# A four-layer hybrid decoder step on eight cores: 2 KB weight runs, tap copies on two queues, and a new order of the odd layers

## Chip, cores and metric

One Trainium2 chip, all 8 cores, one launch. Each core takes one prompt of 2048 rows and 16 of the 128 sample sequences with 8 rows each. No core sends anything to another. The metric is the device time of the slowest core in microseconds.

## What is computed

Four layers over a residual stream of width 1024. Every layer is x <- x + post_norm(mixer(pre_norm(x))) with RMS norms. Layers 0 and 2 are even, 1 and 3 odd.

```
even:  z = h @ w_in (1024 -> 6*512): b, c, h, ga, p, gb
       yA = b * conv3(c*h) * silu(ga)
       yB = scale * (W_grp @ (mean_w(p) - p)) * silu(gb)      windows 2, 4, 8, 16
odd:   z = h @ w_in: u, v, gc, za, zb, gd
       yC = u * (tril(W_s) @ LN(v) + b) * silu(gc)            chunks of 128 rows
       g  = za * sigmoid(zb)
       yD = silu(LN(dwconv31(g))) * silu(gd)
both:  o = concat(y1, y2) @ w_out (1024 -> 1024);  x <- x + rms_norm(o) * g_post
```

conv3, conv31 and the pooling are causal and read history rows: zeros for the prompt, given states for the samples. New states go out as further outputs.

## The kernel before, in words

**Steps.** `all_steps` makes 36 steps: 4 layers, and in each nine blocks b = 0 to 8: four of 256 prompt rows, one of the 128 sample rows (b = 4), four more of 256. Steps 0 to 8 are layer 0, 9 to 17 layer 1, 18 to 26 layer 2, 27 to 35 layer 3; 13 and 31 are odd sample steps. The residual stream goes through HBM: `x_store` writes a step's tiles of 128 rows to y_p, and `x_load` reads the tile that comes six tiles later (`XT` holds six) once the store that frees its place has landed.

**Programs.** Each engine has a program written out by hand (`pe_program`, `act_program`, `dve_program`, `pool_program`, `sp_program`), in which `even(st)` and `odd(st)` list the instructions of a step in a fixed order. Semaphores (`S.name`) join them. Work is staggered: while TensorE projects step st, the output projection and post-norm of st-1 and the pre-norm of st+1 are done in between.

**TensorE.** `inproj(st, c)` (L309) is 32 matmuls of 128x128 by 256 columns for one of the parts; `v_rows` (L319) gives v with rows on partitions; `outproj(st.prev, 0 or 1)` (L339), O0 and O1, are 16 matmuls of 512 columns for each tile; `conv` (L404) is the 31-tap convolution as 128 small matmuls that read RV, a view of BIG; `h_turn` (L353) transposes HB; `stats` (L416) sums YBF and YSQ for the second layer norm; `ln_bcast` (L362) spreads its scale and mean over partitions into ML. The results of all but the last three lie in three PSUM units that go round in the order of `PESEQ`: each result waits until the one three places before it has been read (`unit_free`). The orders are

```python
PESEQ = {"even": ("p", "c", "h", "ga", "O0", "O1", "b", "gb", "mix"),
         "odd": ("za", "zb", "gc", "v", "O0", "O1", "conv", "u", "gd", "mix"),
         "odd samples": ("za", "zb", "gc", "v", "O0", "O1", "u", "gd", "conv", "mix")}
```

`ln_bcast(st.prev)` stands after the second inproj of each step.

**ScalarE, odd step:** (samples: history copy, L582) tanh of zb (L588), `ln_silu(prev)` (L521), silu of gc (L594), `pre_square(nx)` (L486, needs the tile of the next step), v scaled into DVN (L609), `post_square(prev, 0)` and `(prev, 1)` (L503), conv's result with bias (L625), its square YSQ (L629), `h_evac` (L474), the statistics (L635), silu of gd.

**VectorE, odd step:** XEB from tanh and za (L833), `ln_rows(prev)` (L685 and L687, the products with the broadcast), `y_d(prev)` (L695, second half of YB), statistics of v, `h_rows(nx)` (L662), `post_rows(prev, 0)` and `(prev, 1)` (L672, L675), the cast to YBF (L863), `gate` (L813), DG (L870), the mix (L881), first half of YB (L889).

**GpSimd:** scales for the norms (`pre` L960 and L963, `post` L971 and L974, `v_scale`, `ln_scale`), and `load_chunk(n)` (L950). A chunk is [128, 4096] float32 in HBM, 2 MB, cast by the transfer to bf16 in a slot of RING; a layer has eight (six of w_in, two of w_out), RING has 12 slots. Chunks 0 to 7 are issued at the start. Six more are issued around the end of a layer: four behind `pre(st.nx)` of its last step, each when the last step has used its slot's old chunk, and two later in the step.

**SP:** for an odd step, once XEB is there, 16 copies of 32 partitions each from XEB to BIG (L1117), the shifted rows that conv reads; then the stores and loads of tiles; gains; states. The sample history `st_d` is loaded into BIG behind conv of the step before (L1130). In the start `x_load(2)` and `(3)` wait for chunk 3 (L1143), the next two for chunk 7.

## Time and profile before

| | us |
|---|---|
| median of 3 executions | 1287.63 |
| lowest, highest | 1283.49, 1426.26 |
| profiled execution, its time | 1284.04 |
| its span on the slowest core (core 3) | 1283.0 |
| spans of the eight cores | 1270.6 to 1283.0 |
| TensorE busy (matmul) | 1117.3, 87% |
| VectorE, ScalarE, GpSimd busy | 719.3, 478.3, 174.8 |

The profile is one execution, seen on its slowest core. A row of the timeline has the start in us from the span's start, its length in us, the engine (PE TensorE, DVE VectorE, ACT ScalarE, POOL GpSimd, SPq the issue of a DMA by SyncE), the line, the operation, what it writes and reads, how many such instructions the row merges, and in brackets how long the engine was idle before it and what ended that. A DMA row is the issue, not the transfer.

### The profile page before, as it was taken

To read this page: it belongs to the slowest core of one execution; us is meant where nothing else is said; L and a number is where in the kernel's file an instruction comes from. 1 tells how busy PE (TensorE), PEld (TensorE's weight loads), DVE (VectorE), ACT (ScalarE), POOL (GpSimd) and SP (SyncE) were. 2 spreads that over 40 slices of the span, in tenths; PEclk is the share of its full clock that TensorE was granted. 3 is DMA by queue.
4 is the path that set the end of the run, shared out by engine and by line. 5 is a ranking of instruction groups with operands and counts; after the bars stand their busy time and mean duration, and the time that the engine had idled before them with its cause. 6 is when DMAs were issued, how large, how long until landed. Compare 5 with 4: busy or idle time off the path is not lost.

```text
span 1283.0 us, 28643 instructions; the slowest of 8 cores (1270.6 to 1283.0 us)
## 1 busy us (share of the span) xinstructions
PE 1117.3 (87%) x11164; PEld 860.4 (67%) x11164; DVE 719.3 (56%) x1059; ACT 478.3 (37%) x761; POOL 174.8 (14%) x388
## 2 busy tenths in 40 slices
PE   0699999999399978899888999899979998889994
PEld 0587777776277765677586777788847776667762
DVE  1466876773255553455457667777635555445554
ACT  1233334441234342444324344334333434244431
POOL 1012110110111101111201112111111111111100
PEclk9799999999699998999999999999989999899998
DMA  9946731239943436232496323222663243723221
GB/s 160 181 110 132 192 132 34 67 88 184 174 126 101 128 100 178 73 99 75 118 189 133 128 90 111 86 79 80 112 166 97 89 127 104 171 71 104 71 56 50
DMA packets 46085, 146.46 MB, mean 114 GB/s; under 512 B 10720, under 2 KB 11616, under 8 KB 41824
## 3 DMA queue, kind: packets, MB, share of 16 engines
q1 hardware_dynamic: 41056, 110.81, 28.7%
q0 software_dynamic: 4896, 33.82, 16.7%
q8 instruction: 90, 1.47, 0.5%
q14 instruction: 43, 0.35, 0.1%
HBM read 115.57 MB, written 40.50 MB: 122 GB/s over the span
## 4 chain that ended last, share of the span: by engine, by line
PE 54%; DMA 16%; DVE 11%; ACT 6%; issue 5%; SPq 5%; POOL 2%; DVEq 0%; ACTq 0%; POOLq 0%
PE U L309 35%; PE U L339 11%; DMA y_p<-XT 5%; PE U L404 5%; SPq L1117 5%; DMA BIG<-XEB 3%; DMA RING<-w_in 3%; DMA XT<-xp 2%; PE HT L353 2%; ACT BIG L521 2%; DVE YB L695 1%; DVE BIG L687 1%; DVE BIG L685 1%; DVE U L672 1%; DMA BIG<-st_d 1%
## 5 line engine op out<-in xcount | busy, mean ns | idle before, releaser
L309 PE MATMUL U<-H,RING 128*128 128x256 bf16 (+1 forms) x6336 | 683.6, 269 | 6.4 <-ACT H L474 3.3
L309 PEld LDWEIGHTS U<-H,RING 128*128 128x128 bf16 x6336 | 592.2, 99 | 75.7 <-issue 8.7
L339 PE MATMUL U<-RING,YB 128*128 128x512 bf16 x1088 | 246.9, 386 | 37.8 <-DVE YB L695 37.8
L339 PEld LDWEIGHTS U<-RING,YB 128*128 128x128 bf16 x1088 | 106.7, 99 | 171.9 <-issue 54.8
L672 DVE SCALAR_TENSOR_TENSOR U<-U,SM,GPOST 128x1024 f32<-128x1024 f32 x68 | 87.8, 1291 | 57.8 <-POOL SM L974 57.2
L404 PE MATMUL U<-BIG,WP 128*32 128x256 bf16 (+1 forms) x2304 | 72.1, 288 | 51.9 <-DMA BIG<-XEB 42.8
L960 POOL TENSOR_SCALAR SM<-SM 128x2 f32<-128x2 f32 (+1 forms) x36 | 8.4, 233 | 764.1 <-ACT HB L486 764.1
L404 PEld LDWEIGHTS U<-BIG,WP 128*32 128x32 bf16 x2304 | 63.9, 103 | 62.5 <-issue 59.1
L662 DVE SCALAR_TENSOR_TENSOR HB<-XT,SM,GPRE 128x1024 bf16<-128x1024 f32 x68 | 84.5, 1281 | 37.6 <-DMA GPRE<-norm_pre 19.6
L503 ACT ACTIVATE T<-U 128x1024 bf16<-128x1024 f32 x68 | 69.5, 1022 | 65.5 <-PE U L339 65.0
L474 ACT ACTIVATE H<-HT 128x1024 bf16<-128x1024 bf16 x68 | 69.3, 1018 | 62.7 <-PE HT L353 62.7
L486 ACT ACTIVATE HB<-XT 128x1024 bf16<-128x1024 f32 x68 | 71.0, 1045 | 51.2 <-DMA XT<-y_p 35.0
L353 PE MATMUL HT<-IDB,HB 128*128 128x128 bf16 x544 | 43.2, 224 | 50.4 <-DVE HB L662 45.9
L675 DVE TENSOR_TENSOR XT<-XT,U 128x1024 f32<-128x1024 f32 x68 | 83.0, 1221 | 7.1
L353 PEld LDWEIGHTS HT<-IDB,HB 128*128 128x128 bf16 x544 | 33.9, 99 | 60.2 <-issue 57.1
L789 DVE SCALAR_TENSOR_TENSOR T<-BIG,PAR,T 128x256 f32<-128x256 f32 (+1 forms) x144 | 56.5, 465 | 28.6 <-ACT T L551 28.6
L833 DVE SCALAR_TENSOR_TENSOR XEB<-T,U 128x1024 bf16<-128x1024 f32 (+1 forms) x18 | 21.0, 1164 | 90.9 <-ACT T L588 90.9
L319 PE MATMUL U<-RING,H 128*128 128x512 bf16 x272 | 64.4, 391 | 6.0 <-DVE T L839 6.0
L521 ACT ACTIVATE BIG<-BIG,PAR 128x256 f32<-128x256 f32 (+1 forms) x72 | 36.5, 576 | 80.0 <-DVE BIG L687 80.0
L588 ACT ACTIVATE T<-U 128x1024 f32<-128x1024 f32 (+1 forms) x18 | 17.5, 974 | 109.9 <-PE U L309 109.9
L551 ACT ACTIVATE T<-BIG,PAR 128x256 f32<-128x256 f32 (+1 forms) x72 | 29.8, 485 | 73.1 <-DVE BIG L775 73.1
L625 ACT ACTIVATE BIG<-U,PAR 128x256 f32<-128x256 f32 (+1 forms) x72 | 27.4, 463 | 68.9 <-PE U L404 68.9
(90 smaller groups left out, 873.2 us busy)
## 6 DMA issues: line engine op xcount, KB each, us to landing
y_p<-XT SPq DMA_DIRECT2D x64, 512.0 KB, 3.3
RING<-w_in POOLq DMA_DIRECT2D x24, 1024.0 KB, 19.2
XT<-y_p SPq DMA_DIRECT2D x48, 512.0 KB, 4.8
BIG<-XEB SPq DMA_DIRECT2D x256, 71.8 KB, 2.1
XT<-xp SPq DMA_DIRECT2D x16, 512.0 KB, 5.8
RING<-w_out POOLq DMA_DIRECT2D x8, 1024.0 KB, 31.3
BIG<-XEB SPq DMA_DIRECT2D x32, 152.0 KB, 3.5
GPRE<-norm_pre SPq DMA_DIRECT2D x4, 512.0 KB, 8.1
```

The source lines that it names most:

```text
L309: ins = pe.matmul(u4(st, name)[:, g, :], lhsT=RING[:, slot(st, c), k, g * 128:(g + 1) * 128], rhs=H[:, st.si % 2, k, 0:st.n], start=(k == ...
L319: ins = pe.matmul(un(st, "v")[:, ti * 512:(ti + 1) * 512], lhsT=H[:, st.si % 2, k, ti * 128:(ti + 1) * 128], rhs=RING[:, slot(st, 3), k, : ...
L339: ins = pe.matmul(un(st, name)[:, hf * 512:(hf + 1) * 512], lhsT=YB[:, k, ti * 128:(ti + 1) * 128], rhs=RING[:, slot(st, 6 + hf), k, :], s ...
L353: ins = pe.transpose(out=HT[:, k, :], in_=HB[:, ti, k * 128:(k + 1) * 128], identity=IDB[:, :])
L404: ins = pe.matmul(u4(st, "conv")[32 * j:32 * j + 32, J, :], lhsT=WP4[:, m_, q, :], rhs=rhs, start=(m_ == 0), stop=(m_ == 7), tile_position ...
L474: return a.activation(out=out, in_=in_, func=AF.Copy)
L486: a.activation(out=HB[:, ti, :], in_=XT[:, q % NX, :], func=AF.Square, scale=1.0 / 32.0, accum_out=MSP[:, ti:ti + 1]).then_inc(*S.msp.up(( ...
L503: a.activation(out=YSQ[:, :], in_=un(st, "out%d" % ti), func=AF.Square, scale=1.0 / 32.0, accum_out=MSO[:, ti:ti + 1]).then_inc(*S.mso.up( ...
L662: v.scalar_tensor_tensor(out=HB[:, ti, :], in0=XT[:, q % NX, :], scalar=RSP[:, ti:ti + 1], in1=GPRE[:, :], op0=ALU.mult, op1=ALU.mult).the ...
L672: v.scalar_tensor_tensor(out=o, in0=o, scalar=RSO[:, ti:ti + 1], in1=GPOST[:, :], op0=ALU.mult, op1=ALU.mult).then_inc(*S.og.up((st.si, ti)))
L675: v.tensor_tensor(out=x, in0=x, in1=o, op=ALU.add).then_inc(*S.xn.up((st.si, ti)))
L1117: q.dma_start(out=RV[32 * s_:32 * s_ + 32, 4 * j * st.RL:4 * (j + 1) * st.RL], in_=XEB[32 * j:32 * j + 32, s_:s_ + 4 * st.RL]).then_inc(*S ...
```

## The change

- Weights lie in HBM as [layer, part, 8, 128, 512] and a chunk is read in runs of 2 KB (512 float32, 1 KB in bf16), eight for each partition, where it was one run of 16 KB.
- `ln_bcast(st.prev)` moves from behind the second inproj to behind the first, in even and odd steps.
- Of the 16 copies XEB to BIG of a step, SP issues those of j = 0 to 2 (12); the four of j = 3 are issued from ScalarE's queue, behind `ln_silu(prev)` and ahead of silu of gc, with a semaphore of their own (`rva`) that conv and the others wait for.
- The sample history is loaded three steps ahead, cast to bf16 by GpSimd's queue, into a place of its own (`STD`); ScalarE writes it into XEB at the end of the step before.
- Odd sample steps have u ahead of O0. The last step (35) has conv between O0 and O1, the statistics ahead of u and gd, and its own `ln_bcast` ahead of the mix.
- In odd steps ScalarE does `post_square(prev, 0)`, `pre_square(nx)`, `post_square(prev, 1)`, VectorE `post_rows(prev, 0)`, `h_rows(nx)`, `post_rows(prev, 1)`, and GpSimd `post(prev, 0)`, `pre(nx)`, `post(prev, 1)`. In sample steps VectorE's `gate` goes ahead of these.
- At the end of a layer the first two chunks are issued ahead of `pre(st.nx)` (all four in an odd layer).

```diff
 PESEQ = {"even": ("p", "c", "h", "ga", "O0", "O1", "b", "gb", "mix"),
          "odd": ("za", "zb", "gc", "v", "O0", "O1", "conv", "u", "gd", "mix"),
-         "odd samples": ("za", "zb", "gc", "v", "O0", "O1", "u", "gd", "conv", "mix")}
+         "odd samples": ("za", "zb", "gc", "v", "u", "O0", "O1", "gd", "conv", "mix"),
+         "last": ("za", "zb", "gc", "v", "O0", "conv", "O1", "u", "gd", "mix")}
...
+    STD = BIG[:, 2304:3264].bitcast(BF16)
...
         def odd(st):
             inproj(st, 0)
+            ln_bcast(st.prev)
             inproj(st, 1)
-            ln_bcast(st.prev)
             inproj(st, 2)
             v_rows(st)
...
+        def sample_history(st):
+
+            a.wait_ge(*S.xe_in.at(st.si))
+            a.wait_ge(*S.rv.at(st.prev.si))
+            a.wait_ge(*S.rva.at(st.prev.si))
+            a.wait_ge(*S.gh.at(st.prev.si))
+            a.activation(out=xe_hist(st)[:, :, :, 0:30], in_=STD.rearrange("p (g s e) -> p g s e", g=4, s=16),
+                         func=AF.Copy, scale=2.0).then_inc(*S.xeh_a.up(st.si))
...
             ln_silu(st.prev)
+            a.wait_ge(*S.xe.at(st.si))
+            if st.prev.par == 0:
+                a.wait_ge(*S.px_out.at((st.prev.si, "p")))
+            elif st.kind == "s":
+                a.wait_ge(*S.yd.at(st.prev.si))
+            for s_ in range(4):
+                a.dma_start(out=BIG[:, :].bitcast(BF16)[32 * s_:32 * s_ + 32, 12 * st.RL:16 * st.RL],
+                            in_=XEB[96:128, s_:s_ + 4 * st.RL]).then_inc(*S.rva.up(st.si if s_ == 3 else (st.si, s_), 16))
...
             post_square(st.prev, 0)
-            post_square(st.prev, 1)
+            pre_square(st.nx)
+            if st.nx is not None:
+                post_square(st.prev, 1)
...
-            h_rows(st.nx)
-            post_rows(st.prev, 0)
-            post_rows(st.prev, 1)
             if st.kind == "s":
                 gate(st)
+            post_rows(st.prev, 0)
+            h_rows(st.nx)
+            if st.nx is not None:
+                post_rows(st.prev, 1)
...
-            src = w_in[l, ORDER[l % 2][c]] if c < 6 else w_out[l, c - 6]
-            p.dma_start(out=RING[:, n % NSLOT, :, :].rearrange("p k f -> p (k f)"), in_=src).then_inc(
-                *RINGS[n % NSLOT].up(n, 16))
+            src = (w_in[l, ORDER[l % 2][c]] if c < 6 else w_out[l, c - 6]).rearrange("k p f -> p k f")
+            p.dma_start(out=RING[:, n % NSLOT, :, :], in_=src).then_inc(*RINGS[n % NSLOT].up(n, 16))
...
-            pre(st.nx)
             if st.ends:
-                for c in range(4):
-                    load_chunk(n0 + c)
+                load_chunk(n0)
+                load_chunk(n0 + 1)
+            if st.par == 0:
+                pre(st.nx)
+            if st.ends:
+                load_chunk(n0 + 2)
+                load_chunk(n0 + 3)
             if st.par == 1:
                 v_scale(st)
             post(st.prev, 0)
+            if st.par == 1:
+                pre(st.nx)
             post(st.prev, 1)
...
+            if st.par == 1 and st.b == 1:
+                p.wait_ge(*S.yd.at(st.prev.prev.si) if st.prev.prev.par == 1 else S.d.at(st.prev.prev.si))
+                p.dma_start(out=STD, in_=st_d[st.i]).then_inc(*S.xe_in.up(st.si + 3, 16))
```

## Rows read from the trace of the kernel before

**Rows 1.** Busy time, share and instructions of each engine over the span (page, part 1).

```profile
PE 1117.3 (87%) x11164; PEld 860.4 (67%) x11164; DVE 719.3 (56%) x1059; ACT 478.3 (37%) x761; POOL 174.8 (14%) x388
```

**Rows 2.** Who TensorE waited for: us in total, times, longest.

```profile
PE HT L353 <- DVE HB L662: 45.9, 8, 27.2
PE U L404 <- DMA BIG<-XEB: 42.8, 6, 21.7
PE U L339 <- DVE YB L695: 37.8, 16, 8.7
PE U L404 <- ACT DVN L609: 9.1, 1, 9.1
```

**Rows 3.** Timeline, the start, GpSimd and TensorE.

```profile
1.56 3.41 POOL L950 DMA_DIRECT2D RING<-w_in  x6 [0.87 <-POOLq L110]
...
27.21 1.01 PE L353 MATMUL HT<-IDB,HB 128*128 128x128 bf16 x8 [27.21 <-DVE HB L662]
...
59.48 1.01 PE L353 MATMUL HT<-IDB,HB 128*128 128x128 bf16 x8 [11.14 <-DVE HB L662]
...
84.01 7.07 PE L339 MATMUL U<-RING,YB 128*128 128x512 bf16 x32
```

**Rows 4.** Chain that ended last, the start: from, us, what.

```profile
3.34 35.24 DMA RING<-w_in
39.03 16.32 DMA XT<-xp
```

**Rows 5.** DMA queues: packets, MB, share of 16 engines (page, part 3).

```profile
q1 hardware_dynamic: 41056, 110.81, 28.7%
q0 software_dynamic: 4896, 33.82, 16.7%
```

**Rows 6.** Timeline, first step of layer 1.

```profile
285.64 1.18 POOL L950 DMA_DIRECT2D RING<-w_in  x2
...
305.97 1.22 DVE L833 SCALAR_TENSOR_TENSOR XEB<-T,U 128x1024 bf16<-128x1024 f32 x1 [5.65 <-ACT T L588]
...
313.51 10.14 SPq L1117 DMA_DIRECT2D BIG<-XEB  x16
323.32 1.06 ACT L486 ACTIVATE HB<-XT 128x1024 bf16<-128x1024 f32 x1 [14.03 <-DMA XT<-y_p]
...
340.21 5.53 PE L404 MATMUL U<-BIG,WP 128*32 128x256 bf16 x128 [21.74 <-DMA BIG<-XEB]
```

**Rows 7.** Timeline, last step of layer 1, TensorE.

```profile
644.73 5.17 PE L404 MATMUL U<-BIG,WP 128*32 128x256 bf16 x128 [7.47 <-DMA BIG<-XEB]
```

**Rows 8.** Timeline, two steady steps of layer 1.

```profile
388.02 0.54 PE L416 MATMUL ML<-ONESB,T 128*128 128x1 bf16 x16
...
399.79 1.06 PE L362 MATMUL ML<-DG,ONESF 128*128 128x128 f32 x8
400.11 1.02 ACT L588 ACTIVATE T<-U 128x1024 f32<-128x1024 f32 x1 [6.41 <-PE U L309]
...
402.81 1.22 DVE L685 TENSOR_TENSOR BIG<-BIG,ML 128x1024 f32<-128x1024 f32 x1
...
409.24 7.07 PE L339 MATMUL U<-RING,YB 128*128 128x512 bf16 x32 [1.45 <-DVE YB L695]
...
413.17 2.48 DVE L662 SCALAR_TENSOR_TENSOR HB<-XT,SM,GPRE 128x1024 bf16<-128x1024 f32 x2
...
417.03 1.29 DVE L672 SCALAR_TENSOR_TENSOR U<-U,SM,GPOST 128x1024 f32<-128x1024 f32 x1 [1.38 <-POOL SM L974]
```

**Rows 9.** Timeline, sample step of layer 1 and the next, TensorE.

```profile
480.37 8.75 PE L339 MATMUL U<-RING,YB 128*128 128x512 bf16 x32 [3.63 <-DVE YB L695]
...
495.38 2.18 PE L404 MATMUL U<-BIG,WP 128*32 128x128 bf16 x128 [2.41 <-DMA BIG<-XEB]
...
527.87 5.35 PE L404 MATMUL U<-BIG,WP 128*32 128x256 bf16 x128 [4.54 <-DMA BIG<-XEB]
```

**Rows 10.** Timeline, the end, TensorE.

```profile
1266.13 8.48 PE L339 MATMUL U<-RING,YB 128*128 128x512 bf16 x32 [8.70 <-DVE YB L695]
```

More of the change, by code:

```diff
@@ L99, in unit_table @@
     for st in steps:
-        for name in PESEQ["even" if st.par == 0 else "odd" if st.kind == "p" else "odd samples"]:
+        for name in PESEQ["even" if st.par == 0 else "odd samples" if st.kind == "s" else "odd" if st.nx else "last"]:
             if name[0] != "O":
@@ L393, in conv @@
             pe.wait_ge(*S.rv.at(st.si))
+            pe.wait_ge(*S.rva.at(st.si))
             if st.begins:
@@ L421, in odd @@
             inproj(st, 0)
+            ln_bcast(st.prev)
             inproj(st, 1)
-            ln_bcast(st.prev)
             inproj(st, 2)
             v_rows(st)
-            outproj(st.prev, 0)
-            outproj(st.prev, 1)
-            if st.kind == "p":
+            if st.kind == "s":
+                inproj(st, 4)
+                outproj(st.prev, 0)
+                outproj(st.prev, 1)
+                inproj(st, 5)
+                conv(st)
+                h_turn(st.nx, 0)
+                stats(st)
+                h_turn(st.nx, 1)
+            elif st.nx is None:
+                outproj(st.prev, 0)
+                conv(st)
+                outproj(st.prev, 1)
+                stats(st)
+                inproj(st, 4)
+                inproj(st, 5)
+                ln_bcast(st)
+            else:
+                outproj(st.prev, 0)
+                outproj(st.prev, 1)
                 conv(st)
@@ L434, in odd @@
                 inproj(st, 5)
-            else:
-                inproj(st, 4)
-                inproj(st, 5)
-                conv(st)
-                h_turn(st.nx, 0)
-                stats(st)
-                h_turn(st.nx, 1)
             unit_free(st, "mix")
@@ L466, in pe_program @@
                 odd(st)
-        ln_bcast(steps[-1])
         outproj(steps[-1], 0)
@@ L638, in odd @@
                 gd_silu(st)
+            if st.nx is not None and st.nx.kind == "s":
+                sample_history(st.nx)
         pre_square(steps[0])
@@ L1126, in after @@
         def after(st):
-            if st.par == 1 and st.nx is not None and st.nx.kind == "s":
-                q.wait_ge(*S.pp.at((st.si, "conv")))
-                q.dma_start(out=BIG[:, 0:1920], in_=st_d[st.i]).then_inc(*S.xe_in.up(st.nx.si, 16))
             if st.par == 1 and st.kind == "s":
```

31 lines of the change are left out of this document (15 added, 16 removed).

## The prediction

> **What bounds the kernel now.** I read the page's busy times first: TensorE is busy for 1117.3 of 1283.0 us [rows 1], so at most 166 us can go as long as its own work stays, and the change takes no matmul away. The list of who waited for whom comes next, for TensorE alone [rows 2]: 45.9 us for HB, the normalised rows that it transposes, 42.8 for the copies BIG<-XEB that conv reads, 37.8 for the last half of YB (16 times), 9.1 once for DVN. These four are 136 us and are what the change can move. The timeline then gives each wait its place: the start [rows 3], the first step of layer 1 [rows 6], its last step [rows 7], a steady odd step [rows 8], the sample step with the one behind it [rows 9], and the end [rows 10]. The terms below are made against the profiled execution, 1284.04 us with a span of 1283.0; the median shown is 1287.63, 0.3% more, and the two undisturbed times lie either side of 1284, so I take no correction.
>
> **Weights in 2 KB runs.** The software queue's 4896 packets took 16.7% of 16 engines' 1283 us, 0.70 us each; those of the hardware queue took 28.7% over 41056, 0.143 us each [rows 5]. A weight packet is one partition's 16 KB read and 8 KB written. My reading of the long waits: each engine takes one packet of each queue in turn. The 16 copies of step 9 have 32 partitions each, 512 rows, 32 for each engine. They begin at 313.51 and conv starts at 340.21 [rows 6]: 26.7 us over 32 is 0.83 us a turn, a weight packet (0.70) and a copy's own 0.13. At the start, tile 0, tile 1 and the gains are 24 such turns, 20 us, and TensorE begins at 27.21 [rows 3]. The change cuts a weight packet by eight. By bytes that is 0.09 us, so a turn falls to 0.22 and 32 turns to 7 us. The other bound is the hardware queue's 0.143 us a packet: then a 2 MB chunk has 64 per engine, 9.2 us in place of 5.6, and the stream of weights is 1.6 times slower. I take the value by bytes, because that queue's packets carry 2.7 KB on average, also more than the 1 KB written here.
>
> The Trainium skill (DMA: Bandwidth & Descriptors, Queues, rings and completion order) says that an engine drains a whole packet, typically 9 to 17 descriptors, from one queue before it switches. The rows do not fit that for today's descriptors: eight or nine of 0.70 us would be some 6 us a turn, against 0.83 measured. By that rule at 9 to 17 descriptors of 0.09 us a turn after the change would be 0.8 to 1.5 us, as long as now. What it would do here is the first rival.
>
> *Start.* TensorE begins at 27.21 and stops again until 59.48 for rows 256 and on [rows 3], whose load is issued only once chunk 3 has landed (38.6) and then takes 16.3 us [rows 4]. With short turns the first begins near 15 and the second load takes about 5. But the weights' bytes are the same: 4 chunks in 35.24 us [rows 4], 8.8 each with the tiles beside them, so chunk 5 lands near 56. The last inproj of step 0 then ends near 60 and step 1, four inprojs long, reaches its first outproj near 75 to 77, where it was 84.01 [rows 3]. Chunk 7 is there by about 70. I take -8; the bounds are 0 (the weights come 10% later) and -11, the whole wait.
>
> *Step 9, first of layer 1.* Conv waited 21.74 us. Three things go. Two of the six chunks are issued 10 to 13 us before the 285.64 of now, ahead of pre(), so their 16 us of transfer are past when the copies start. Turns are short, so tile stores and loads (16 rows an engine for two tiles) take 5 us and not 18: the copies needn't stand behind x_load, and can be issued from 307.3, when XEB is done, not 313.51. And the squares of step 10 stood in front of the rows v on ScalarE and waited for their tile until 323.32 [rows 6]; now v comes first. SP's 12 issues at 0.63 us (10.14 over 16) end at 315, the copies land at 317 to 320, TensorE is there at 318.5. Next late: that landing, 2 us. With the idle gone, the clock stays at its upper level (O0 and O1 took 8.75 us behind a stall, 7.07 without one [rows 8, 9]), which I count as 2 us. -22; bounds -10 and -24.
>
> *Step 17, last of layer 1.* Conv waited 7.47 us for copies that shared the engines with four chunks [rows 7]. The chunks now come as soon as za, zb, gc and v are done, within the 15 us before outproj 0, right on top of the copies; only the short turns save it. -7; bounds +5 (turns as now) and -9.
>
> *Step 27.* The 9.1 us for DVN [rows 2] is the same queue of squares on ScalarE in layer 3. -9, bounds -4 and -11.
>
> **Layer norm broadcast behind the first projection.** In a steady odd step TensorE issues it at 399.79, after zb; ScalarE's tanh, released by zb, starts at 400.11; VectorE does XEB and only then, at 402.81, the first of the two products with the broadcast [rows 8]. So the broadcast isn't the late input, tanh is. Moved ahead of zb, its 1.06 us delays zb, tanh, XEB, both products, ScalarE's silu, YB and so the outproj, while TensorE reaches the outproj no later. The wait there, 1.45 us at 409.24, becomes 2.45: +1.0 a step (bounds 0.9 to 1.06, the row's overlap with its neighbours). Nothing in VectorE's order lets the product go first. In layer 2's first step VectorE's pool sums stand ahead of it, so there it costs nothing.
>
> **Steady odd steps, order of ScalarE and VectorE.** The two squares for the next step move behind the first post_square, and h_rows behind post_rows(0). Before, h_rows (2.48 us at 413.17) filled idle time: VectorE still sat 1.38 us before post_rows at 417.03 [rows 8]. Now v and post_square(0) come about 0.9 us earlier, but h_rows, post_rows(1) and the cast to YBF follow in one run (2.5 us, then 1.29 for the product [rows 8] and about as much for the sum, then 0.7), and the cast is what the statistics (388.02 in the step before [rows 8]) wait for. Written out against YB: post_rows(0) begins 7.2 us after it, h_rows 9.8, its first tile is there at 11.0 where conv ends at 10.95, post_rows(1) at 12.3, the cast ends at 15.45, statistics at 15.65 in place of 14.85. +0.8, bounds 0 (slack that I miss) and 2.48. The ring runs longer for every step, since the next one hangs on TensorE. Eleven steps (10, 11, 12, 15, 16, 17 and 28, 29, 30, 33, 34) at 1.8: +20, bounds 0 and +30.
>
> **Four tap copies on ScalarE's queue.** SP saves 4 x 0.63 = 2.5 us before conv. In a steady step conv follows the outproj without a wait, so this hides. ScalarE pays four issues, for which no row exists: bounds 0.35 us (none of SP's is shorter) and 0.7, about 2.5 us in all, in front of silu(gc), which outproj 1 needs 3.5 us later than outproj 0; it hides there. In the sample step it doesn't (below). Behind the sample step conv waits 4.54 us for the copies [rows 9], with 3.6 us less of outproj to cover them: 2.5 earlier there, twice, -5, bounds -2 and -8.
>
> **Sample history ahead, sample step reordered.** Before, the outproj waited 3.63 and conv 2.41 us [rows 9], and v ahead of them some 3, with the history's load and its copy at the head of the chain. Now tanh follows zb at once, XEB is done 2 us earlier and YB 3.1. u (1.8 us) moves into the gap ahead of the outproj. But O0 takes the PSUM unit of gc, and silu(gc) stands behind four copies that wait for YB of the step before: O0 starts near 480.4, as now. What is gained is u's time, conv's wait (12 issues, begun 3 us earlier) and the statistics: next step's first matmul near 498.3, 4.5 earlier. Two such steps, -9; bounds -4 and -16.
>
> **Last block.** O1 goes behind conv and fills time there, but the statistics and the products of its layer norm come later, and VectorE's order still has the mix and YB's first half ahead of the products. TensorE works without a gap up to the mix on either order, so the final wait of 8.70 us [rows 10] stays and the delay of zb comes on top: +2, bounds -5 and +4.
>
> **Sum.** -8 -22 -7 -9 -5 -9 +20 +2 = -38: 1284 - 38 = 1246 us.
>
> **Rivals.** *A, turns stay as long.* If an engine takes several 2 KB pieces in one turn, the copies wait as now: nothing at the start (0), step 9 keeps the earlier chunks and the freed v (-10), step 17 0, step 27 -5, samples -14, against +22: 1277. The 0.83 us a turn, one packet, speaks against it.
> *B, the weight stream slows.* 1 KB writes might not run at the rate of 8 KB ones. It decides at the start, where step 1's outproj needs chunk 7. At 8 us a chunk it lands by 67 to 70; at 2.3 times that, 18.4, at 150, 66 us behind 84. Without the start's 8: 1254 + 66 = 1320. It turns the sign from 114 us, 1.7 times slower, and the row-based bound above is 1.6. Later chunks have over 60 us and don't matter. For it: the packets' count; against it: even 0.143 us a packet stays under 1.7.
> *C, GpSimd builds eight times the descriptors.* Six DMAs of 128 rows took 3.41 us, 0.57 each [rows 3]; if all of it grows by eight it is 4.6. Nine of them end at 39 us and only then come the first scales: the start gains nothing (+8) and loses 2, and steps 8, 17 and 26 lose 3.5 each as post() stands behind two loads: 1266. The Trainium skill (DMA: Bandwidth & Descriptors, Anatomy of one DMA) says that many descriptors can be emitted before the cost shows; no row tells. Between 0.57 and 4.6 I take near 1.5, towards the measured row, which hides at both places.
>
> **Chances.** Forecast 0.60, A 0.16, B 0.12, C 0.12. Within a fifth or so the forecast's bounds reach past 1258, where faster by 2% ends (2% is about what a measurement of this kernel can tell from no change). Faster: 0.54 + 0.05 of A + 0.07 of C = 0.66; same: 0.24; slower, most of B: 0.10. The range goes from 1215 (a bigger start, no loss in the steady steps) to 1290 (A whole, part of B).
>
> **What would show it.** Right: some 33,000 packets in the software queue and about the same share; TensorE's first wait near 15; conv's wait in steps 9, 17 and 27 under 3 us; the wait for YB in steady steps 2.4 us where it was 1.45, and a new small wait before the statistics; steady period 37.6 for 35.8. Wrong: a first outproj later than 84 us (B), GpSimd's loads over 3 us (C), copies that land 20 us after their issue (A), or steady steps no longer than before.

## The result, and the profile after

| | before | after |
|---|---|---|
| median, us | 1283.6 | 1275.25 |
| lowest, highest | 1283.21, 1426.26 | 1274.24, 1277.6 |
| ratio, 95% interval | | 0.9937 [0.9919, 0.9955] |

The change gains 0.6%, 8 us, where 38 were forecast. Both columns are five executions each on the same chip. Some executions of every kernel here, such as the one of 1426.26, are disturbed and some per cent longer: all ratios leave them out, and e7 and e10, where half were of this kind, have no median below. The profiled execution has a span of 1275.3 on its slowest core, core 7.

The page's busy times and DMA queues (packets, MB, share of 16 engines), after, against [rows 1, 5]:

```profile
PE 1127.3 (88%) x11164; PEld 861.4 (68%) x11164; DVE 717.7 (56%) x1059; ACT 480.2 (38%) x761; POOL 195.4 (15%) x390
...
q1 hardware_dynamic: 37312, 102.89, 27.2%
q0 software_dynamic: 33856, 34.80, 21.8%
q10 hardware_dynamic: 3456, 5.95, 1.8%
```

TensorE is busy 10 us longer with the same 11,164 matmuls; 7.3 us of it are in the outprojs, part of which ran at the lower clock (below). The software queue's packets are seven times as many. It holds each DMA engine for 278 us (21.8% of 1275.3) where it was 214 (16.7% of 1283.0), 30% more for 3% more bytes. The mean packet takes 0.131 us (0.218 x 16 x 1275.3 / 33856) where the forecast by bytes had 0.09.

Who TensorE waited for, after (us in total, times, longest), against [rows 2]:

```profile
PE U L341 <- DVE YB L724: 44.4, 16, 9.7
PE HT L355 <- DVE HB L691: 40.8, 15, 13.4
PE U L407 <- DMA BIG<-XEB: 18.0, 5, 7.9
PE U L341 <- ACT T L617: 12.5, 2, 6.3
PE ML L419 <- DVE T L894: 6.5, 6, 2.6
```

The wait for the tap copies fell from 42.8 to 18.0 and the 9.1 for DVN is gone. Against that YB costs 44.4 (37.8), silu of gc 12.5 (a new line: 6.3 in each sample step) and the cast to YBF 6.5 (new). HB gave back only 5 of 45.9 although its two waits in the start fell by 13.3 (38.3 to 25.0): the other six made 7.6 us before and the other thirteen make 15.8 now.

The chain that ended last, in the start, after, against [rows 4]:

```profile
38.85 10.91 DMA XT<-xp
```

The timeline after: the start, against [rows 3]; the first step of layer 1, against [rows 6]; conv in step 27.

```profile
1.55 5.48 POOL L983 DMA_DIRECT2D RING<-w_in  x6 [0.87 <-POOLq L111]
...
13.44 1.01 PE L355 MATMUL HT<-IDB,HB 128*128 128x128 bf16 x8 [13.44 <-DVE HB L691]
...
53.90 1.01 PE L355 MATMUL HT<-IDB,HB 128*128 128x128 bf16 x8 [11.59 <-DVE HB L691]
...
79.09 7.07 PE L341 MATMUL U<-RING,YB 128*128 128x512 bf16 x32
...
285.91 3.01 SPq L1114 DMA_DIRECT2D y_p<-XT  x2
301.60 2.12 SPq L1106 DMA_DIRECT2D XT<-y_p  x2
303.98 7.70 SPq L1158 DMA_DIRECT2D BIG<-XEB  x12
...
320.37 6.48 PE L407 MATMUL U<-BIG,WP 128*32 128x256 bf16 x128 [7.92 <-DMA BIG<-XEB]
...
932.23 6.05 PE L407 MATMUL U<-BIG,WP 128*32 128x256 bf16 x128 [7.53 <-DMA BIG<-XEB]
```

The first wait is 13.44 for 27.21, but the second is still 11.59 (11.14): the rows from 256 on are loaded only behind chunk 3, which is there no earlier (their load begins at 38.85, before at 39.03), and that load takes 10.91 us (16.32), where the forecast had 5. In step 9 the tiles' store is issued at 285.91 and the load that waits for it at 301.60, 15.7 us later; conv waits 7.92 us, and 7.53 in step 27, where DVN's wait had hidden the copies before. They were close behind it: on two of the eight cores of the kernel before (0 and 7) it is the copies that end the wait in step 27, after 8.38 and 9.81 us.

The outproj of the kernel before that follows the one in [rows 8]:

```profile
445.05 7.07 PE L339 MATMUL U<-RING,YB 128*128 128x512 bf16 x32 [1.44 <-DVE YB L695]
```

The timeline after, steady steps, against [rows 8], with the broadcast, tanh and the first product; then the sample step and the one behind it, step 19 of layer 2, and the end, against [rows 9, 10]:

```profile
353.25 8.75 PE L341 MATMUL U<-RING,YB 128*128 128x512 bf16 x32 [2.74 <-DVE YB L724]
...
391.86 7.07 PE L341 MATMUL U<-RING,YB 128*128 128x512 bf16 x32 [2.35 <-DVE YB L724]
...
402.88 0.61 PE L355 MATMUL HT<-IDB,HB 128*128 128x128 bf16 x8 [0.32 <-DVE HB L691]
...
407.32 0.54 PE L419 MATMUL ML<-ONESB,T 128*128 128x1 bf16 x16 [0.33 <-DVE T L894]
...
415.59 1.06 PE L364 MATMUL ML<-DG,ONESF 128*128 128x128 f32 x8
...
420.30 1.02 ACT L603 ACTIVATE T<-U 128x1024 f32<-128x1024 f32 x1 [7.30 <-PE U L311]
...
421.50 1.22 DVE L863 SCALAR_TENSOR_TENSOR XEB<-T,U 128x1024 bf16<-128x1024 f32 x1 [5.89 <-ACT T L603]
...
423.00 1.22 DVE L714 TENSOR_TENSOR BIG<-BIG,ML 128x1024 f32<-128x1024 f32 x1
...
429.44 7.07 PE L341 MATMUL U<-RING,YB 128*128 128x512 bf16 x32 [2.35 <-DVE YB L724]
...
465.73 8.92 PE L341 MATMUL U<-RING,YB 128*128 128x512 bf16 x32 [6.27 <-ACT T L617]
...
513.27 0.61 PE L355 MATMUL HT<-IDB,HB 128*128 128x128 bf16 x8 [2.69 <-DVE HB L691]
...
697.87 0.74 PE L355 MATMUL HT<-IDB,HB 128*128 128x128 bf16 x8 [2.79 <-DVE HB L691]
...
1258.33 8.57 PE L341 MATMUL U<-RING,YB 128*128 128x512 bf16 x32 [9.65 <-DVE YB L724]
```

From 391.86 to 429.44 are 37.58 us; before, from 409.24 to 445.05, 35.81. The wait for YB is 2.35 for 1.45, HT waits 0.32 for HB and the statistics 0.33 for the cast. The product starts right behind XEB, 6.4 us after the broadcast is done (415.59 + 1.06), so the broadcast wasn't what it waited for. In four steady steps (10, 15, 28, 33) the outproj behind the wait ran 8.75 us, as at 353.25, the duration that [rows 9] shows behind a stall. The granted clock of that stretch is 0.80, the mean of a part at the lower of TensorE's two levels (1.2 GHz) and a part at the upper (2.4); of the stretch at 391.86 (7.07 us) it is 1.00. Before, all steady ones took 7.07.

**Where the 7.7 us come from.** Differences between the two profiled executions, cut at the start of a step's first outproj (step 1: 84.01 and 79.09; step 10: 373.43 and 353.25; and so on). The forecast's terms are laid on the same cuts, with +1.8 for each of the eleven steady steps and the copies behind the sample step in their stretch. One core can be some us off another in a stretch, so the last column has the same cuts with the median of all eight cores on either side (its parts needn't add up; the median span fell by 7.6):

| stretch | forecast | measured, slowest cores | median of eight cores |
|---|---|---|---|
| start | -8 | -4.9 | -3.3 |
| to step 10 (conv of step 9) | -22 | -15.3 | -16.0 |
| eight steady steps (10, 11, 15, 16, 28, 29, 33, 34) | +14.4 | +18.8 | +17.8 |
| steps 12 to 14 and 30 to 32, sample steps inside | -10.4 | -3.0 | +2.0 |
| step 17 | -5.2 | -7.8 | -6.7 |
| steps 18 to 27 | -9 | +3.0 | -2.2 |
| last step | +2 | +1.5 | +1.6 |

### The profile page after: what moved, and what is told of

Same layout as the page of the kernel before. It is cut to its first block, busy times and chain, and to the rows that moved or that the text cites. A ratio compares the mean times of both kernels' runs of the same rounds, so it can differ in the third digit from the quotient of the medians.

```text
span 1275.3 us, 28700 instructions; the slowest of 8 cores (1268.0 to 1275.3 us)
## 1 busy us (share of the span) xinstructions
PE 1127.3 (88%) x11164; PEld 861.4 (68%) x11164; DVE 717.7 (56%) x1059; ACT 480.2 (38%) x761; POOL 195.4 (15%) x390
## 3 DMA queue, kind: packets, MB, share of 16 engines
q1 hardware_dynamic: 37312, 102.89, 27.2%
q0 software_dynamic: 33856, 34.80, 21.8%
## 4 chain that ended last, share of the span: by engine, by line
PE 56%; DVE 14%; DMA 9%; issue 7%; ACT 6%; POOL 3%; ACTq 2%; SPq 2%; DVEq 0%; POOLq 0%
PE U L311 38%; PE U L341 10%; DMA y_p<-XT 3%; PE U L407 3%; DMA RING<-w_in 3%; DVE U L701 2%; PE HT L355 2%; DMA BIG<-XEB 2%; SPq L1158 2%; DVE BIG L716 2%; DVE BIG L714 2%; ACT BIG L533 2%; ACTq L611 1%; DVE HB L691 1%; DVE XT L704 1%
## 5 line engine op out<-in xcount | busy, mean ns | idle before, releaser
L311 PE MATMUL U<-H,RING 128*128 128x256 bf16 (+1 forms) x6336 | 691.4, 270 | 12.3 <-DMA RING<-w_in 5.9
L341 PE MATMUL U<-RING,YB 128*128 128x512 bf16 x1088 | 254.2, 394 | 56.9 <-DVE YB L724 44.4
L407 PE MATMUL U<-BIG,WP 128*32 128x256 bf16 (+1 forms) x2304 | 69.1, 280 | 19.0 <-DMA BIG<-XEB 18.0
L407 PEld LDWEIGHTS U<-BIG,WP 128*32 128x32 bf16 x2304 | 61.2, 100 | 29.4 <-issue 26.6
L355 PE MATMUL HT<-IDB,HB 128*128 128x128 bf16 x544 | 42.8, 223 | 42.1 <-DVE HB L691 40.8
L321 PE MATMUL U<-RING,H 128*128 128x512 bf16 x272 | 61.6, 379 | 1.1 <-DVE T L869 1.1
L1014 POOL TENSOR_SCALAR SM<-MV 128x2 f32<-128x2 f32 (+1 forms) x18 | 3.4, 190 | 335.1 <-DVE MV L882 335.1
## 6 DMA issues: line engine op xcount, KB each, us to landing
RING<-w_out POOLq DMA_DIRECT2D x8, 1024.0 KB, 38.1
```

Source lines behind the costliest of these rows:

```text
L311: ins = pe.matmul(u4(st, name)[:, g, :], lhsT=RING[:, slot(st, c), k, g * 128:(g + 1) * 128], rhs=H[:, st.si % 2, k, 0:st.n], start=(k == ...
L321: ins = pe.matmul(un(st, "v")[:, ti * 512:(ti + 1) * 512], lhsT=H[:, st.si % 2, k, ti * 128:(ti + 1) * 128], rhs=RING[:, slot(st, 3), k, : ...
L341: ins = pe.matmul(un(st, name)[:, hf * 512:(hf + 1) * 512], lhsT=YB[:, k, ti * 128:(ti + 1) * 128], rhs=RING[:, slot(st, 6 + hf), k, :], s ...
L355: ins = pe.transpose(out=HT[:, k, :], in_=HB[:, ti, k * 128:(k + 1) * 128], identity=IDB[:, :])
L407: ins = pe.matmul(u4(st, "conv")[32 * j:32 * j + 32, J, :], lhsT=WP4[:, m_, q, :], rhs=rhs, start=(m_ == 0), stop=(m_ == 7), tile_position ...
```

## The experiments

Ratios are to the kernel before on the same chip; "worth" is the difference to the change's 0.9937 times 1283.6 us, good to 3 to 5 us, for e5 to 6 and for e6 and e7 to 9. Waits are TensorE's on the slowest core of the profiled execution. "By stretches" means the cuts of the table above, medians of the eight cores, against the change. Steps 9 and 27 came out 2.8 and 5.2 us shorter even in e7, whose edit touches neither, so that much of a ratio need not come from the edit.

**1. Length of a run.** The change with 16 KB runs (e2), and the kernel before with 2, 4 and 8 KB runs alone (e3, e10, e9).

```diff
-    w_in = din("w_in", [4, 6, 128, 4096])
+    w_in = din("w_in", [4, 6, R, 128, 4096 // R])     # R = 8, 4, 2; w_out alike
...
+            src = (...).rearrange("r p f -> p r f")
```

> The changed kernel with weights read in runs of 16 KB as before; nothing else. Theory 1 (the 2 KB runs shorten the turn that a copy or a tile waits for): the start goes back to 27 us (+5 to +8), conv in step 9 waits 15 us or more where it waits 7.9, and step 17, where the chunks now come right on top of the copies, waits 10 us or more where it waits 1.1: 1295 to 1310 us. Rival (the gain comes from the earlier chunks and the freed rows v): 1270 to 1280 us.

> The kernel before with weights in 2 KB runs; nothing else. Theory 1: start -5, step 9 about -10, step 17 about -6, steady steps stay at 35.8: 1258 to 1268 us, so faster than the whole change. Rival (the runs do nothing without the earlier chunks): 1280 to 1286 us.

> The kernel before with weights in runs of 4 KB (four per partition and chunk) and nothing else changed. Theory, on the same line: a packet of 0.21 us, first wait 15.5 to 17 us, conv's wait in step 9 6 to 9 us, time 1255 to 1261, a little above the 1252 of 2 KB. Rival (turns of several short packets): first wait and conv's wait no lower than at 8 KB.

> The kernel before with weights in runs of 8 KB (two per partition and chunk) and nothing else changed. Theory: an engine takes one weight packet between two packets of another queue, so waits fall in proportion to the packet's length. 0.70 us at 16 KB and 0.131 at 2 KB give on a line 0.37 us at 8 KB. TensorE's first wait (27.2 at 16 KB, 14.1 at 2 KB) should be 19 to 21 us, conv's wait in step 9 (21.7 and 4.75) 11 to 14 us, the time 1266 to 1272. Rival: the turn is a number of packets that grows as they get shorter, or the cost sits elsewhere: then 8 KB stays at 27 and 21 us, and the time at 1282.

| run | time, ratio and interval | packet, us | first wait | conv's wait, step 9 | tile load issued to conv, step 9 | weight packets for each row, step 9 |
|---|---|---|---|---|---|---|
| 16 KB (before) | 1283.6 | 0.70 | 27.2 | 21.7 | 34.5 | 0.6 of 0.79 us |
| 8 KB (e9) | 1272.55, 0.9929 [0.9907, 0.9951] | 0.38 | 17.7 | 21.9 | 35.4 | 1.5 of 0.39 us |
| 4 KB (e10) | 0.9799 [0.9778, 0.982] | 0.21 | 14.3 | 9.1 | 24.8 | 1.9 of 0.21 us |
| 2 KB (e3) | 1252.45, 0.9789 [0.9772, 0.9806] | 0.12 | 14.1 | 4.75 | 19.3 | 2.6 of 0.11 us |
| 16 KB in the change (e2) | 1306.32, 1.0205 [1.0172, 1.0239] | | 24.5 | 23.1 | | |

The waits for the copies and at the start, kernel before with 8 KB and with 2 KB runs:

```profile
PE U L404 <- DMA BIG<-XEB: 41.5, 6, 21.9
...
PE HT L353 <- DVE HB L662: 38.6, 8, 17.7
```

```profile
PE HT L353 <- DVE HB L662: 31.3, 7, 14.1
PE U L404 <- DMA BIG<-XEB: 25.7, 8, 4.7
```

Shorter runs alone give 27 us, and taking them out of the change costs 34: they are more than the whole gain. The rest of the change lost 19 us beside them, and 26 without them (e2 against before). Rival A's time is out: the waits fell. The eight cores agree: conv's wait in step 9 is 21 to 25, 19 to 22, 7 to 9 and 4 to 7 us at 16, 8, 4 and 2 KB.

But the law of the forecast does not hold. From the tile load to conv an engine handles 16 rows of the tiles and 32 of the copies, 48 in all: 0.72, 0.74, 0.52 and 0.40 us each. The "packet" of the table is the mean over the software queue, and 800 of its packets are no weights (32 chunks of 128 rows are 4096 of 4896). The last column is the stretch of step 9 alone: the queue's time and bytes there give the length of a weight packet, and its bytes over 768 rows of the other queue give how many passed for each row. It is not one: 0.6 at 16 KB, 2.6 at 2 KB. At 8 KB 1.5 packets of 0.39 take as long as 0.6 of 0.79 or longer, which is why step 9 is no shorter there; at 2 KB 2.6 of 0.11 take 0.3 us. By the rule of the Trainium skill weighed in the prediction (DMA: Bandwidth & Descriptors, Queues, rings and completion order: 9 to 17 descriptors before the engine switches) a turn of 2 KB runs would be 1.1 us or more, an estimate from nine of 0.12; the two or three of these runs lie between that and one.

**2. The broadcast.** The change with `ln_bcast` back behind the second inproj (e1), and the kernel before with nothing but its move (e14).

```diff
             inproj(st, 0)
-            ln_bcast(st.prev)
             inproj(st, 1)
+            ln_bcast(st.prev)
```

> The changed kernel with the layer norm broadcast back behind the second inproj, in even and odd steps; nothing else. Theory 1 (the broadcast delays tanh and with it the whole chain to YB): the wait for YB falls from 2.35 to about 1.45 us in each of 12 steady steps and by 0.9 in a few others, 14 x 0.9 = 13 us, and the four outprojs that took 8.75 us at the lower clock go back to 7.07 (another 7): 1255 to 1262 us. Rival (the broadcast is hidden, the longer steps come from the new order of squares and rows alone): 1273 to 1277 us, wait for YB unchanged.

> The kernel before with nothing but the broadcast moved ahead of the second projection. The step of the prediction: +1.0 us of wait ahead of each steady outproj (1.45 becomes 2.45) in 11 steps, +11, time 1294 to 1296. Second theory: behind a wait of 2.4 us some outprojs run at the lower clock (8.75 us where 7.07), four or more of them, +7 besides: 1300 to 1303. Rival: without the new order the products have slack and the move costs nothing or less than 5 us: 1284 to 1288, so that its cost in the change comes from its meeting with the new order.

e1: 1257.24, 0.9827 [0.9801, 0.9853]: taking the move out of the change gives 14 us. e14: 1297.58, 1.0168 [1.0137, 1.0199]: putting it into the kernel before costs 22. A steady outproj in e1 and one in e14:

```profile
385.48 7.07 PE L341 MATMUL U<-RING,YB 128*128 128x512 bf16 x32 [1.45 <-DVE YB L724]
```

```profile
405.71 8.60 PE L339 MATMUL U<-RING,YB 128*128 128x512 bf16 x32 [2.34 <-DVE YB L695]
```

The wait is 1.45 us without the move and 2.34 with it, in either company, as forecast. What the forecast lacked is the duration in the second fence: behind the longer wait the outproj ran 8.60 us in place of 7.07, at a granted clock of 0.82 for 1.00. It did so in seven steady steps of e14 (11, 15, 17, 28, 30, 33 and 35; 8.5 to 8.8), in four of the change and in none of e1. By stretches e1 gives back 10.5 us in the eight steady steps and 5.0 around the sample steps. Wait and clock together make 14 to 22 us of a term of 11.

**3. Order of the odd steps.** e6 takes the squares and rows of the next step back ahead of the post-norm (all odd steps but a layer's first). e4 leaves the change's order and puts `ln_rows(prev)` ahead of XEB on VectorE, which tests where the broadcast's place would pay.

```diff
# e4, VectorE
                 v.wait_ge(*S.rv.at(st.prev.si))
+            ln_rows(st.prev)
             v.wait_ge(*S.th.at(st.si))
...
-            ln_rows(st.prev)
             y_d(st.prev)
# e6, VectorE; ScalarE and GpSimd alike
+            if not st.begins:
+                h_rows(st.nx)
             post_rows(st.prev, 0)
```

> The changed kernel in which all odd steps but a layer's first have the next step's squares, scale and rows ahead of the post-norm again, on ScalarE, GpSimd and VectorE. Theory 1 (rows behind post_rows(0) are late for the transposes and the cast late for the statistics): the waits of 0.3 us for HB and 0.33 for YBF go, the post_rows of tile 0 come 0.9 us later without harm, a steady step falls from 37.57 to about 36.7 us; the step behind the samples loses its wait of 2.7 us for HB: 12 x 0.85 + 2 x 2.5 = 15 us: 1258 to 1263 us. Rival (the new order pays in the sample steps and where O0's unit is freed late): no change or slower, 1274 us or more.

> The changed kernel with one move on VectorE: the two products of the layer norm of the step before (ln_rows) stand ahead of XEB, not behind it, so that they run while TensorE does zb. Theory 1 (the moved broadcast costs only because its reader stands behind tanh): YB is ready about 2.5 us or more earlier, the wait for YB of 2.35 us goes in all steady steps, 12 x 2.35 = 28 us and the dips of the clock with it, samples a little: 1238 to 1248 us. Rival (tanh, silu and XEB then queue behind each other and XEB or the copies for conv become the late ones): 1260 us or more, a wait of conv for the copies in steady steps.

e6: 1260.49, 0.9872 [0.9808, 0.9937]; undoing gives 8 us, though the interval reaches the change's ratio. In steady steps the waits for HB and the cast are gone and the period is 36.96 between two outprojs of 7.07 us. By stretches the eight steady steps give back 3.5 us, 0.4 a step where 0.8 was forecast, and the stretches around the sample steps 7.5: the sum of 9 comes out near, but not where it was placed. e4: 1236.95, 0.9675 [0.9647, 0.9703]; -34 us, the largest gain of a single edit, by moving two instructions:

```profile
383.34 7.07 PE L341 MATMUL U<-RING,YB 128*128 128x512 bf16 x32
...
394.97 0.61 PE L355 MATMUL HT<-IDB,HB 128*128 128x128 bf16 x8 [0.93 <-DVE HB L691]
...
399.40 0.54 PE L419 MATMUL ML<-ONESB,T 128*128 128x1 bf16 x16 [0.33 <-DVE T L894]
...
419.01 7.07 PE L341 MATMUL U<-RING,YB 128*128 128x512 bf16 x32
```

```profile
PE U L341 <- DVE YB L724: 13.7, 2, 9.6
```

No outproj of a steady step waits for YB (both waits left are elsewhere, 9.6 us at the end), none of them runs at 8.75, and the period is 35.67. HT now waits 0.93 us, the next in line. By stretches 18.2 us come from the eight steady steps and 16.6 from around the sample steps, while the last step loses 4.3. I read the early broadcast and the early products as a pair of which the change made the first half. The products ahead of XEB with the broadcast in its old place were not run, so that it takes both is not shown.

**4. Chunks at a layer's end.** e5 issues them late: in an even layer where they were before, at the end of layer 1 behind both `post`. e15 leaves them early and cuts the stores of the pooling and convolution states, pb_p and ca_p, to 8 of 128 partitions.

```diff
# e5, GpSimd
-            if st.ends:
-                load_chunk(n0)
-                load_chunk(n0 + 1)
             if st.par == 0:
                 pre(st.nx)
-            if st.ends:
-                load_chunk(n0 + 2)
-                load_chunk(n0 + 3)
+            if st.ends and st.par == 0:
+                for c in range(4):
+                    load_chunk(n0 + c)
...
+            if st.ends and st.par == 1:
+                for c in range(4):
+                    load_chunk(n0 + c)
# e15, SP; ca_p alike
-                q.dma_start(out=pb_p[i], in_=pool_hist(st, 0)[:, :, 0, 256:271])
+                q.dma_start(out=pb_p[i][0:8], in_=pool_hist(st, 0)[0:8, :, 0, 256:271])
```

> The changed kernel with the four chunks of a layer's last step issued late again: behind pre(st.nx) in an even layer, behind both post() in an odd one. Theory 1 (the earlier chunks put more of the weight stream on top of the copies and of the tiles for the next layer, so they cost and don't gain): conv's wait falls from 7.9 to 5 us in step 9 and from 7.5 to 4.5 in step 27, step 17 from 1.1 to under 1: 1266 to 1271 us. Rival (as predicted, the earlier chunks clear the way for the copies): the waits in steps 9 and 27 grow to over 10 us, 1280 us or more.

> The change, with the stores pb_p and ca_p at the end of layers 0 and 2 cut from 128 partitions to 8 (the other 120 partitions of these two outputs are not written). Theory: the early chunks cost time because they run beside those stores of 60 and 8 byte rows, and the tile stores behind them in SP's queue come late. Then the two tiles' store in step 9 lands in about 10 us (15 in the change), conv's waits in steps 9 and 27 fall from 7.9 and 7.5 to under 5 us, and the time is 1264 to 1269, as with late chunks (1266). Rival: it is the stream of early chunks itself that delays the tiles: store 14 to 16 us, conv's waits over 6.5 us, time 1272 to 1277.

e5: 1266.03, 0.9892 [0.9853, 0.9931]; 6 us faster than the change. e15: 1264.65, 0.9858 [0.9839, 0.9877]; 10 us, and it leaves out most of two outputs. DMA issues around the end of layer 0 (KB each, median us to landing), after and with the chunks late, and e15's timeline there:

```profile
y_p<-XT SPq DMA_DIRECT2D x2, 512.0 KB, 15.2
...
pb_p<-BIG SPq DMA_DIRECT2D x1, 30.0 KB, 11.2
ca_p<-BIG SPq DMA_DIRECT2D x1, 4.0 KB, 22.1
```

```profile
y_p<-XT SPq DMA_DIRECT2D x2, 512.0 KB, 10.1
...
pb_p<-BIG SPq DMA_DIRECT2D x1, 30.0 KB, 3.7
ca_p<-BIG SPq DMA_DIRECT2D x1, 4.0 KB, 6.6
```

```profile
290.14 3.01 SPq L1114 DMA_DIRECT2D y_p<-XT  x2
...
299.20 2.26 SPq L1106 DMA_DIRECT2D XT<-y_p  x2
...
319.73 5.35 PE L407 MATMUL U<-BIG,WP 128*32 128x256 bf16 x128 [3.04 <-DMA BIG<-XEB]
```

The forecast booked the early issue as a gain: 16 us of transfer past before the copies start. But an even layer ends with two stores of 60 and 8 byte rows, and early chunks run beside them: ca_p lands after 22.1 us where it took 6.6, and the tiles' store behind them in SP's queue after 15.2 where it took 10.1. With the small stores cut the store lands in 9.1 us (290.14 to 299.20), conv waits 3.04 us in step 9 and not at all in step 27.

All eight cores say the same of the stores, and less of step 9. At the end of layer 0 ca_p lands after 20 to 25 us on the cores of the change, and after 4 to 7 with late chunks; the tiles' store takes 13 to 18, 8 to 10 with late chunks and 7 to 10 in e15. Step 27 is 38.1 to 38.3 us long in e15 and 44 to 50 in the change. With early chunks and whole stores step 27 is 42 to 47 in e6 and 39 to 45 in e7, so it varies between executions, and so does step 9: its median is 43.9 us in e15 and 44.1 in e7, which has the whole stores. So the meeting with these stores, and not the stream's own weight, is shown as the cost in step 27. In step 9 the landing of the tiles' store shows it, but the length of the step can't be told from what varies between executions. The weights lose too. The software queue from 880 to 898 us (packets, MB, share of 16 engines), at the end of layer 2, after and in e15:

```profile
q0 software_dynamic: 1270, 1.29, 99.1%
```

```profile
q0 software_dynamic: 1833, 1.86, 98.7%
```

A packet takes 0.225 us (0.991 x 16 x 18 / 1270) beside the small stores and 0.155 without most of them. The Trainium skill (DMA: Bandwidth & Descriptors, Specifications) says that a transfer under 512 bytes is done as a read, a change and a write. No run here shows that step itself; that such rows slow what runs beside them, these do.

**5. ScalarE's queue.** The change with all 16 copies on SP (e11).

```diff
# SP; ScalarE's four and the waits for `rva` go
-                for j in range(3):
+                for j in range(4):
```

> The change with all 16 tap copies on SP's queue again, the rest as changed. Forecast of the prediction: this part is worth 2.5 us in each step behind a sample step (two of them), so 5 us: 1280. Theory after the runs so far: behind the sample step TensorE's wait for the copies is gone either way and another input (HB, silu of gc) is late, so the time stays within 2 us of the change's 1275, and conv's waits in steps 9 and 27 grow by 2.5 us each since those copies are the last input there: 1278 to 1281. If ScalarE's four issues of 0.6 us in front of silu of gc were the cost, it would be faster: 1270, with the 6.27 us waits for silu of gc in steps 13 and 31 down to under 4.

1283.79, 1.0001 [0.9983, 1.0019]: the part is worth 8 us, give or take 3, where 5 were forecast. But it is not worth them where the forecast put them. By stretches e11 is 3.0 us longer in step 17, 2.7 in the last step and 2.3 in step 9, and not longer (0.05) around the sample steps. There conv waits more for its copies (3.2 to 4.6 us for 0.6 to 1.5 behind the sample step, on all cores and in both layers), but HB's 2.1 to 3.0 us behind it and silu of gc's 6.2 ahead of it shrink or go (the wait there is YB's 2.9 to 3.4 now): with late copies, the next input was waiting anyway. That was the theory on record for these steps; its guess that the rest grows in steps 9 and 27 misses steps 17 and the last. On the slowest core conv waits 10.89 us in step 9 (7.92 in the change) and 12.48 in step 27 (7.53), but over the cores both spread by more than they differ: 4 to 11 and 5 to 12 in e11, 5 to 9 and 5 to 11 in the change.

SP's issues took 10.95 us for 16 and 7.70 for 12, 3.25 less. The Trainium skill (DMA: Bandwidth & Descriptors, Issuing engines are not separate DMA queues) says that a second issuing engine saves only time of the sequencer. The 3.0 of step 17 and the 2.7 of the last step agree.

**6. Sample steps and last step.** e7 puts silu of gc ahead of ScalarE's four copies in sample steps, and `ln_rows` ahead of the mix in the last.

```diff
# e7, ScalarE
             a.activation(out=g4(st, T2), in_=u4(st, "gc"), func=AF.Silu)
+            if st.kind == "s":
+                last_copies()
...
# VectorE
+            if st.nx is None:
+                ln_rows(st)
             v.wait_ge(*S.pp.at((st.si, "mix")))
```

> The changed kernel with two moves that lie in different stretches. In the sample steps silu of gc stands ahead of ScalarE's four copies, which wait for YB; in the last step VectorE does the layer norm's products ahead of the mix. Theory 1: the outproj of steps 13 and 31 waits 2.6 us or so for YB where it waited 6.27 for silu of gc (2 x 3.5 us), and the last wait for YB falls from 9.65 to about 6.7 us: 1262 to 1267 us. Rival (silu of gc isn't what O0 waits for, the copies or v are; at the end the mix comes later by what the products gain): 1272 us or more.

0.9868 [0.9806, 0.9929], roughly -9 us. By stretches 2.7 of it lie around the sample steps and 3.0 at the end, as intended; the rest lies in steps 9 and 27, which the edit leaves alone. The outproj of the sample step waited 2.94 us for YB where it had been 6.27 for silu of gc, the last one 6.70 where 9.65; conv then waited 2.66 for its copies:

```profile
458.10 8.75 PE L341 MATMUL U<-RING,YB 128*128 128x512 bf16 x32 [2.94 <-DVE YB L729]
...
471.30 3.19 PE L407 MATMUL U<-BIG,WP 128*32 128x128 bf16 x128 [2.66 <-DMA BIG<-XEB]
```

**7. Do the costs add up?** The change with the broadcast and the order back and the chunks late (e13).

> The change with three of its parts undone together: the broadcast back behind the second projection, the old order of squares and rows in odd steps that do not begin a layer, and the chunks at a layer's end late. Each alone took 18, 15 and 9 us off the 1275.25 of the change. If they are separate costs, all three take 42: 1233 us, ratio 0.961. If broadcast and order compete for the same wait (removing one hides the other), the first two together give 18 to 24 and the time is 1242 to 1248. In both cases no wait for YB over 1.5 us in steady steps and a steady period of 35.7 to 35.9.

1235.18, 0.9672 [0.9642, 0.9701]: 34 us for the three, where single undos by ratio give 14, 8 and 6. By stretches they add up: the eight steady steps give 13.9 for 10.5 (e1) and 3.5 (e6), those around the sample steps 12.8 for 5.0 and 7.5, and steps 9 and 27 together 9.3 for the 8.5 of e5. They don't compete for one wait.

**8. All moves together.** e8 is the change with e4, e5, e6 and e7; e12 has ScalarE's copies in sample steps behind the scaled v as well.

```diff
# e12 against e8, ScalarE
-            if st.kind == "s":
-                last_copies()
...
                 copy(DVN[:, 0:512], VS).then_inc(*S.vn_a.up(st.si))
+                last_copies()
```

> The changed kernel with the products of the layer norm ahead of XEB (as in the earlier run), the old order of squares and rows in all odd steps but a layer's first, silu of gc ahead of the copies in sample steps, the products ahead of the mix in the last step, and the chunks issued late. Theory 1 (the costs lie in different places and add): from 1237 us another 12 x 1.2 for HB and the statistics, 5 behind the samples, 2 x 2.2 in them, 3 at the end, 5 at the layers' beginnings: 1205 to 1215 us, a steady step at 34.4 us. Rival (with YB early another chain, the post-norm that frees PSUM for u and gd, or the copies for conv, takes over): 1220 us or more, new waits before u, gd or conv.

> The version with all moves (1215.2), and in sample steps ScalarE's four copies behind the scaled v instead of behind silu of gc. Theory: in the version of before the second outproj half of the sample step waits 3.78 us for v, which stands behind the four issues that wait for YB's semaphore; with the copies behind v this wait falls under 1 us, twice, and the time is 1208 to 1212. Rival: the copies then land later and conv of the sample step waits 3 us more for them: no difference, 1213 to 1217.

e8: 1215.23, 0.9492 [0.9446, 0.9537]. It beats both kernels, by 5.1 and 4.5%. e12: 1218.26, 0.9485 [0.9454, 0.9515], no difference. O1 of the sample step in e8 and conv in e12:

```profile
455.96 3.61 PE L341 MATMUL U<-RING,YB 128*128 128x512 bf16 x16 [3.78 <-ACT T L638]
```

```profile
464.88 3.20 PE L407 MATMUL U<-BIG,WP 128*32 128x128 bf16 x128 [3.45 <-DMA BIG<-XEB]
```

The 3.78 us for v went and 3.45 us for the copies came: the rival was right.

## Why the prediction was wrong

The direction was right and 1275 lies in the range, but the size was not: -8 for -38. Of the 30 us missed, by e13, some 16 are gains that stayed small (-42 measured for the change without its three losing parts, -58 forecast) and 14 are losses taken too small (34 for 20).

**Short runs** (start and step 9). That short runs shorten these waits held, and they are the gain. The step that failed is the law behind the terms, "each engine takes one packet of each queue in turn", and with it the turn of 0.22 us: it measured 0.40, with 2.6 weight packets to a row. The law had seemed to fit by two slips that cancel. The 26.7 us were divided by the 32 rows of the copies alone, while [rows 6] show a tile's load landing only at 323.32, in the middle of them; and 0.70 us is a mean over packets of which 800 are no weights, a weight packet took 0.79. Step 9 gave 15.3 for 22. The start gave 4.9 for 8: the first wait fell as forecast, the second load took 10.91 us for 5.

**Early chunks.** The step "their 16 us of transfer are past when the copies start" failed in sign: they met the state stores of an even layer, which the forecast did not list (6 to 10 us).

**Step 27.** Forecast -9 from DVN's wait alone; what is late next was not asked there. The copies were, by 7.53 us: steps 18 to 27 gave +3.0, by the median of the cores -2.2. The difference is mostly a stretch in layer 2 that took 3 to 4 us more on two of the eight cores, this one among them (HB at 697.87, 2.79 us).

**Step 17**: -7.8 where -7 and a steady step's +1.8 were forecast.

**Broadcast.** The reading of the chain (tanh is the late input, the move only delays it) and +0.9 of wait a step were right. The lower clock behind the longer wait was not foreseen, though [rows 8, 9] showed both durations: steady pairs, with the new order in them, cost +4.7 for +3.6.

**Order of squares and rows**: 9 forecast, all in steady steps; by e6 about 3.5 there and 7.5 around the sample steps.

**ScalarE's copies**: 5 forecast, behind the sample steps, where they are worth nothing, as HB was the next late input; 8 measured, in steps 17, 9 and the last. That the sum is near is luck.

**Sample steps**: -9 and the copies' -5, with two steady steps' +3.6 in the same stretches, make -10.4; measured -3.0 between the slowest cores and +2.0 between the medians. "O0 starts near 480.4, as now" failed: that silu of gc stands behind the four copies was seen, but it cost 6.27 us of wait where YB had cost 3.63, and behind it HB was late by 2.69 us.

**Last step**: +1.5 for +2; the final wait grew from 8.70 to 9.65.

**Rivals.** A's 1277 lies close to the time measured, and that is luck: several 2 KB pieces do pass in one turn, as A has it, but the copies don't wait as before, and e3 alone gained 27 us. B and C: the first outproj came at 79.09, not behind 84; the weight stream held the engines 1.3 times as long, under B's 1.7; GpSimd's six loads took 5.48 us, 0.91 each for 0.57, below the 1.5 taken. The Trainium skill's sentence that many descriptors come before their cost shows is borne out: eight times the descriptors, 1.6 times the time.

What stays open is why the weight packets that pass for each row grow from 0.6 to 2.6 as they get shorter, what makes steps 9 and 27 differ between executions of like kernels, and why some steady outprojs behind a 2.35 us wait ran at the lower clock and others didn't.

## What to carry to other kernels

Where a bulk stream and small late-needed copies share the DMA engines, the length of the stream's runs sets how long the copies wait: 2 KB for 16 KB was worth 2.1% here, though the stream itself held each engine for 249 us (e3) and 278 (the change) in place of 214. Count how many of its packets pass for each row of the copies; half the length need not be half the wait (8 KB). Moving a producer ahead (the broadcast) did not pay while its reader stayed behind: alone it cost 1.7%, with the reader it ended 1.5% below a kernel in which neither had moved (0.9675 against 0.9827). Where a wait is removed or a transfer moved, list what else is in that window, small stores of the same queue too. And read a stretch on all cores before a difference of one core is put down to an edit.

## What the runs showed of the hardware

- A weight packet read as float32 and written as bf16 took 0.79, 0.39, 0.21 and 0.11 us at 16, 8, 4 and 2 KB read (step 9): 0.05 to 0.06 us for each KB.
- Between two rows of SP's queue a DMA engine passed 0.6, 1.5, 1.9 and 2.6 of these weight packets (step 9).
- A wait of 2.35 us ahead of TensorE's outproj was followed by the lower clock in some steps (8.75 us at a granted clock of 0.80, for 7.07 at 1.00), a wait of 1.45 us in none of the steady ones.
- An issue by ScalarE took 0.5 to 0.7 us (2.99 us for four in step 9), like SP's.
- Stores of 60 and 8 byte rows landed in 3 to 9 us without the weight stream beside them, and in 11 to 25 with it.
